# Latent attention: queries and keys projected already turned, head by head

### What does this kernel compute?

```
q = (rms_norm(c_q) @ w_uq)            # 256 -> 8 heads x (64 plain + 32 rotary)
kv = rms_norm(c_kv) @ w_ukv           # 128 -> 8 heads x (64 key + 64 value)
q_rope, k_rope = axial_rope(...)      # latent tokens only; k_rope is shared by all heads
k = concat([k_nope, broadcast(k_rope)])
out = softmax(q k^T / sqrt(96)) v     # context queries read context keys; last layer: latent queries only
```

### What was edited?

The weights of a head become the stationary operand and the latents stream past, so that a head's queries, or two heads' keys, come out with features on the partitions and up to 512 tokens along the bank. For queries the weights are laid out on the host with 128 columns per head: 64 plain, 32 rotary and the 32 rotary again with their halves exchanged. VectorE multiplies the 64 rotary rows in PSUM by rows of cosines and sines (a new load), adds the two halves back into PSUM, and ScalarE and VectorE split the result. Values are projected as before, two tiles to a bank. The shared rotary keys are turned once per layer, split into head 0's rows, and copied to heads 1 to 3 by DMA; the second group keeps them. All eight banks form one ring. VectorE's rotation of the shared keys moves behind its split of the weights.

```diff
+HEAD_W = 2 * MLA_NOPE
+
+
+def latent_weights(kit, l, q, g):
+
+
+    QW, KVW = HG * HEAD_W, HG * (MLA_NOPE + MLA_V)
+    uq_raw, ukv_raw = kit.at("uq_raw", [P, 2, QW], (187, 130)[g]), kit.at("ukv_raw", [P, KVW], (191, 199.5)[g])
+    w_raw = kit.sig("lat_w_raw", 16)
+    q.dma_start(uq_raw[:], kit.io["mla_w_uq"][l, g].rearrange("(t p) n -> p t n", p=P)).then_inc(w_raw.sem, 16)
+    q.dma_start(ukv_raw[:], kit.io["mla_w_ukv"][l, g]).then_inc(w_raw.sem, 16)
...
+    makes = []
+    for g in range(HEAD_GROUPS):
+        first = [("k", g, p, c) for c in range(3) for p in range(HG // 2)] + [("v", g, t, 0) for t in range(0, ALL_TILES, 2)]
+        queries = [("q", g, h, c) for h in range(HG) for c in range(3 if context_too else 2)]
+        if g == 0:
+            first[2:2] = [("kr", g, 0, c) for c in range(3)]
+        while first or queries:
+            makes += first[:1] + queries[:1]
+            first, queries = first[1:], queries[1:]
...
-            def stage(g, t):
-                b = t % 2
-                act.wait_ge(made.sem, made[(g, t)])
-                at = tiles.index((g, t))
-                if at >= 2:
-                    act.wait_ge(turned.sem, turned[tiles[at - 2]])
-                if t in q_tiles:
-                    q = ps[:, b, 0:QW].rearrange("p (h e) -> p h e", h=HG)
-                    w = MLA_NOPE if t < LAT_TILES else MLA_QK
-                    act.activation(q_st[:, b, :, 0:w], q[:, :, 0:w], ACT.Copy)
-                kv = ps[:, 2 + b, 0:KVW].rearrange("p (h e) -> p h e", h=HG)
-                act.activation(k_st[:, b, :, 0:MLA_NOPE], kv[:, :, 0:MLA_NOPE], ACT.Copy)
-                act.activation(vh[:, t], kv[:, :, MLA_NOPE:], ACT.Copy).then_inc(staged_a.sem, 1)
...
-            def turn_hi(g, t):
-                b = t % 2
-                act.wait_ge(turned.sem, turned[(g, t)])
-                cols = slice(t * P, (t + 1) * P)
-                if t in q_tiles:
-                    act.activation(qh[:, :, cols], ps[0:MLA_QK, 4 + b, :].rearrange("p (h c) -> p h c", h=HG), ACT.Copy)
-                act.activation(kh[:, :, cols], ps[0:MLA_QK, 6 + b, :].rearrange("p (h c) -> p h c", h=HG),
-                               ACT.Copy).then_inc(t_hi.sem, 1)
+            def high(m):
+                kind, g, i, c = m
+                bank = make_bank(m)
+                if kind == "v":
+                    act.wait_ge(made.sem, made[m])
+                    act.activation(vh[:, i:i + 2], bank.rearrange("p (t h e) -> p t h e", t=2, h=HG), ACT.Copy).then_inc(m_hi.sem, 1)
+                    return
+                cols, n = span(c)
+                if kind == "q":
+                    act.wait_ge(roped.sem, roped[m]) if c < 2 else act.wait_ge(made.sem, made[m])
+                    act.activation(qh[:, i, cols], bank[0:MLA_QK, 0:n], ACT.Copy).then_inc(m_hi.sem, 1)
+                elif kind == "kr":
+                    act.wait_ge(made.sem, made[m])
+                    act.activation(kh[MLA_NOPE:MLA_QK, 0, cols], bank[MLA_NOPE:MLA_QK, 0:n], ACT.Copy).then_inc(m_hi.sem, 1)
+                else:
+                    act.wait_ge(made.sem, made[m])
+                    for s in range(2):
+                        last = act.activation(kh[0:MLA_NOPE, 2 * i + s, cols], bank[s * MLA_NOPE:(s + 1) * MLA_NOPE, 0:n], ACT.Copy)
+                    last.then_inc(m_hi.sem, 1)
...
-                    pool.tensor_copy(k_st[:, t % 2, :, MLA_NOPE:], bcast(kr[:, t, :], 1, HG)).then_inc(k_roped.sem, 1)
+                if g == 0:
+                    pool.wait_ge(lo_d.sem, lo_d[("kr", 0, 0, 2)])
+                    for h in range(1, HG):
+                        for parts_ in (kh, kl):
+                            pool.dma_start(parts_[MLA_NOPE:MLA_QK, h, :], parts_[MLA_NOPE:MLA_QK, 0, :]).then_inc(kr_spread.sem, 16)
...
-                if t < LAT_TILES:
-                    q = ps[:, b, 0:QW].rearrange("p (h e) -> p h e", h=HG)[:, :, MLA_NOPE:]
-                    dve.tensor_tensor(q_st[:, b, :, MLA_NOPE:], q, bcast(rope[:, t, 0, :], 1, HG), ALU.mult)
-                    sin = bcast(rope[:, t, 1, :], 1, HG)
-                    link(dve, swap_halves(dve, halves(rt[:, b]), halves(q), halves(sin)))
-                    dve.tensor_tensor(q_st[:, b, :, MLA_NOPE:], q_st[:, b, :, MLA_NOPE:], rt[:, b], ALU.add).then_inc(q_roped.sem, 1)
-                else:
-                    dve.tensor_copy(mx[:, b, 0:1], kit.ones[:, 0:1]).then_inc(q_roped.sem, 1)
-                kv = ps[:, 2 + b, 0:KVW].rearrange("p (h e) -> p h e", h=HG)
-                dve.tensor_tensor(vl[:, t], kv[:, :, MLA_NOPE:], vh[:, t].bitcast(F32), ALU.subtract).then_inc(v_split.sem, 1)
...
+            def low(m):
+                kind, g, i, c = m
+                bank = make_bank(m)
+                if kind == "k":
+                    cols, n = span(c)
+                    dve.wait_ge(m_hi.sem, m_hi[m])
+                    for s in range(2):
+                        last = dve.tensor_tensor(kl[0:MLA_NOPE, 2 * i + s, cols], bank[s * MLA_NOPE:(s + 1) * MLA_NOPE, 0:n],
+                                                 kh[0:MLA_NOPE, 2 * i + s, cols].bitcast(F32), ALU.subtract)
+                    last.then_inc(lo_d.sem, 1)
+                    return
+                if kind == "v":
+                    dve.wait_ge(m_hi.sem, m_hi[m])
+                    dve.tensor_tensor(vl[:, i:i + 2], bank.rearrange("p (t h e) -> p t h e", t=2, h=HG), vh[:, i:i + 2].bitcast(F32),
+                                      ALU.subtract).then_inc(lo_d.sem, 1)
+                    return
+                cols, n = span(c)
+                rows = slice(0, MLA_QK)
+                out, hi = (ql, qh)
+                if kind == "kr":
+                    rows = slice(MLA_NOPE, MLA_QK)
+                    out, hi = (kl, kh)
+                dve.wait_ge(m_hi.sem, m_hi[m])
+                dve.tensor_tensor(out[rows, i, cols], bank[rows, 0:n], hi[rows, i, cols].bitcast(F32), ALU.subtract).then_inc(lo_d.sem, 1)
+
+            def rotate(m):
+
+                _, g, h, c = m
+                bank = make_bank(m)
+                cols, n = span(c)
+                rows, other = slice(MLA_NOPE, MLA_QK), slice(MLA_QK, P)
+                dve.wait_ge(made.sem, made[m])
+                if h == 0 and c == 0:
+                    dve.wait_ge(rot_in.sem, rot_in[g])
+                link(dve, dve.tensor_tensor(rt[MLA_NOPE:P, :], bank[MLA_NOPE:P, :], rot[MLA_NOPE:P, cols], ALU.mult))
+                dve.tensor_tensor(bank[rows, :], rt[rows, :], rt[other, :], ALU.add).then_inc(roped.sem, 1)
...
-            def make(g, t):
-                b = t % 2
-                at = tiles.index((g, t))
-                if at >= 2:
-                    pe.wait_ge(q_roped.sem, q_roped[tiles[at - 2]])
-                    pe.wait_ge(v_split.sem, v_split[tiles[at - 2]])
-                cols = slice(t * P, (t + 1) * P)
-                if t in q_tiles:
+            def make(m):
+                kind, g, i, c = m
+                bank = make_bank(m)
+                at = makes.index(m)
+                if at >= M_RING:
+                    past = makes[at - M_RING]
+                    pe.wait_ge(lo_d.sem, lo_d[past])
+                if kind == "kr":
+                    t0, n = GROUPS[c]
+                    pe.wait_ge(kr_ready.sem, kr_ready["kr"])
+                    for t in range(n):
+                        wide = kr_wide[:, t0 + t:t0 + t + KR_AHEAD + 1, :].rearrange("p t n -> p (t n)")
+                        last = pe.transpose(bank[0:MLA_QK, t * P:(t + 1) * P], wide, kit.ident[:])
+                elif kind == "v":
+                    for t in range(2):
+                        cols = slice((i + t) * P, (i + t + 1) * P)
+                        last = three_pass(pe, bank[:, t * HG * MLA_V:(t + 1) * HG * MLA_V], [a[:, 2, cols] for a in (ch, cl)],
+                                          [a[:, HG * MLA_NOPE:] for a in (ukvh, ukvl)], True, True)
+                elif kind == "k":
+                    cols, n = span(c)
+                    last = three_pass(pe, bank[:, 0:n], [a[:, i * P:(i + 1) * P] for a in (ukvh, ukvl)],
+                                      [a[:, 2, cols] for a in (ch, cl)], True, True)
+                else:
+                    cols, n = span(c)
                     for k in range(2):
-                        three_pass(pe, ps[:, b, 0:QW], [a[:, k, cols] for a in (ch, cl)], [a[:, k] for a in (uqh, uql)],
-                                   k == 0, k == 1)
-                three_pass(pe, ps[:, 2 + b, 0:KVW], [a[:, 2, cols] for a in (ch, cl)], [a[:] for a in (ukvh, ukvl)],
-                           True, True).then_inc(made.sem, 1)
-
-            def turn(g, t):
-                b = t % 2
-                at = tiles.index((g, t))
-                pe.wait_ge(staged_a.sem, staged_a[(g, t)])
-                pe.wait_ge(q_roped.sem, q_roped[(g, t)])
-                pe.wait_ge(k_roped.sem, k_roped[(g, t)])
-                if at >= 2:
```

(196 more changed lines are left out.)

### What does the profiler show before the change?

One profiled execution on the slowest core, in us unless ns is written; L12 is line 12 of the kernel. 1 busy time (PEld: TensorE's weight loads), 2 busy tenths in 40 slices (PEclk: granted clock), 3 DMA queues, 4 the chain that ended last, 5 costly groups with the idle time before them and its releaser, 6 DMA issues. The chain is left out here.

```text
span 3982.1 us, 53330 instructions
## 1 busy us (share of the span) xinstructions
PE 3653.1 (92%) x19652; PEld 3080.0 (77%) x19652; DVE 2195.1 (55%) x4010; ACT 1447.7 (36%) x2941; POOL 1098.1 (28%) x963
## 2 busy tenths in 40 slices
PE   7979996989779899999999899969897889999997
PEld 3668996877667688888888679958786768888886
DVE  5468436766676444444444583367676554544554
ACT  3341125766623522222222412257573252222222
POOL 1121120111100054454554421201110005544554
PEclk8989977999889999999999899779998999999999
DMA  5245200010234110111111162000104311111111
GB/s 204 103 167 184 82 4 30 8 39 1 86 119 161 43 37 27 42 42 42 42 32 32 70 208 69 4 27 6 38 7 164 148 43 43 53 53 42 48 52 52
DMA packets 151495, 263.95 MB, mean 66 GB/s; under 512 B 8616, under 2 KB 120377, under 8 KB 148890
## 3 DMA queue, kind: packets, MB, share of 16 engines
q1 hardware_dynamic: 141628, 211.33, 15.9%
q0 software_dynamic: 5776, 44.04, 2.8%
q10 hardware_dynamic: 3920, 6.29, 0.5%
HBM read 228.05 MB, written 33.59 MB: 66 GB/s over the span
## 5 line engine op out<-in xcount | busy, mean ns | idle before, releaser
L2860 POOL TENSOR_TENSOR x<-x,mlp_tmp 128x512 f32<-128x512 f32 x576 | 785.5, 1396 | 1324.0 <-DVE mlp_tmp L2841 1318.9
L2841 DVE TENSOR_TENSOR mlp_tmp<-psum,gate 128x512 f32<-128x512 f32 x576 | 391.6, 688 | 273.3 <-POOL x L2860 194.7
L152 PE MATMUL psum<-act_hi,w_hi 128*128 128x512 f32 (+1 forms) x1280 | 472.7, 369 | 14.4 <-DVE w_lo L2819 14.4
L153 PE MATMUL psum<-act_lo,w_hi 128*128 128x512 f32 (+1 forms) x1280 | 472.1, 369 | 0.0
L154 PE MATMUL psum<-act_hi,w_lo 128*128 128x512 f32 (+1 forms) x1280 | 472.0, 369 | 0.0
L152 PE MATMUL psum<-w_hi,hidden_hi 128*128 128x512 f32 x1152 | 449.9, 391 | 0.0
L153 PE MATMUL psum<-w_lo,hidden_hi 128*128 128x512 f32 x1152 | 448.5, 389 | 0.0
L154 PE MATMUL psum<-w_hi,hidden_lo 128*128 128x512 f32 x1152 | 448.3, 389 | 0.0
L2833 DVE TENSOR_TENSOR hidden_lo<-square,hidden_hi 128x512 fp32r<-128x512 f32 x160 | 102.3, 639 | 592.0 <-ACT hidden_hi L2805 592.0
L2797 ACT ACTIVATE relu<-psum 128x512 f32<-128x512 f32 x160 | 88.8, 555 | 666.4 <-PE psum L154 666.4
L1811 DVE TENSOR_REDUCE att_max<-psum 128x1 f32<-128x512 f32 (+2 forms) x272 | 217.8, 801 | 182.1 <-PE psum L154 182.0
(11 more groups left out here) (365 smaller groups left out, 8101.4 us busy)
## 6 DMA issues: line engine op xcount, KB each, us to landing
w_raw<-in_mlp_w SPq DMA_DIRECT2D x128, 512.0 KB, 3.8
side_w<-in_w_ada SPq DMA_DIRECT2D x40, 1024.0 KB, 6.4
w_raw<-in_w_in SPq DMA_DIRECT2D x32, 512.0 KB, 4.8
hy_ahead<-in_hy_ahead POOLq DMA_DIRECT2D x8, 2048.0 KB, 12.1
open_tab<-in_hy_ahead POOLq DMA_DIRECT2D x8, 1024.0 KB, 13.5
spec_scratch<-open_staged SPq DMA_DIRECT2D x16, 512.0 KB, 2.7
hy_spec<-spec_scratch SPq DMA_DIRECT2D x16, 512.0 KB, 3.6
hy_back<-in_hy_back POOLq DMA_DIRECT2D x2, 4096.0 KB, 29.4
```

What stands on the lines that cost most here:

```text
L152: pe.matmul(out, lhs[0], rhs[0], start=start, stop=False)
L153: pe.matmul(out, lhs[0], rhs[1], start=False, stop=False)
L2841: dve.tensor_tensor(tmp[:, j % 2, :], ps[:, 4 + j % 4, :], gate[:, int(t >= LAT_TILES), 512 * h:512 * h + 512], ALU.mult).then_inc(gated.s ...
L2860: pool.tensor_tensor(a, a, tmp[:, j % 2, :], ALU.add).then_inc(added.sem, 1)
```

### How fast was the old version?

| what | us |
|---|---|
| median of 3 runs | 3979.78 (3978.28 to 3980.43) |
| profiled execution, its own time | 3983.89 |
| its span in the profile | 3982.1 |
| TensorE busy in the span | 3653.1 (92%) |
| VectorE busy | 2195.1 (55%) |
| ScalarE busy | 1447.7 (36%) |

### Faster or slower?

New time over old: 1.0053, so slower.

| kernel | median us | runs | ratio to before, 95% interval |
|---|---|---|---|
| before | 3979.78 (3976.07 to 3982.06) | 5 | |
| changed | 4000.92 (3996.25 to 4003.96) | 5 | 1.0053 (1.0038 to 1.0068) |

The change costs 21 us. The profiled execution of the changed kernel took 3999.27 us, its span is 3997.5 us. The first fence gives stretches of the first projection stage and of the start of its scores (length, busy us of PE, PEld, DVE, ACT, POOL with instructions, granted clock, DMA share, GB/s).

What follows compares the result with a forecast made beforehand. VectorE was to bound the four projection stages at about their old length; stage changes of +1, 0, +1.5 and 0 us plus half a microsecond for wider weights made +3 us, so 3983 us, range 3972 to 3999.

Steps and rivals of the forecast that it cites:

- TensorE relieved by 3 to 4 us a stage: In each projection stage, TensorE's passes and transposes of about 26 us become about 22 us, plus one for rotary keys.
- VectorE becoming the limit: In the projection stages, VectorE's new work of 27.3 us sets the pace, at about the old length.
- one slot of 0.60 us per 512-column operation: VectorE in the projection stages: each 512-column operation takes 0.60 us whatever the number of partitions, giving 27.3 us of work.
- the four stages at +3 us together: Projection stages at +1, 0, +1.5 and 0 us, with half a microsecond for wider weights, +3 us together.
- Wider weights at half a microsecond in all: Wider query weights, laid out with more columns per head, were to add half a microsecond to the kernel.
- The rival with its 4008 us: TensorE at half clock in parts of the stage, idle longer before scores: 7 us a stage, 4008 us; chance of slower 0.23.
- ScalarE and the copies of the rotary keys off the path: In the projection stages, ScalarE has less to do and the DMA copies of rotary keys land within the stage.

### Why was the prediction wrong?

- The main cause: after the change VectorE sets the pace of the four projection stages and has more to do than TensorE had before, since most of its 512-column operations take a slot of about 0.72 us and not 0.60. The stages took 149.5 us together instead of 134.5 (means of two traces each), 15.0 of the 21 us. With the rotation's two operations left out, the stages fell to 108.2 us and the kernel to 3955.0 us, below the 3979.3 us of before measured beside it.
- TensorE relieved by 3 to 4 us a stage, and VectorE becoming the limit: right. Without the rotation TensorE is full at full clock in the middle of the first stage; its passes take 24.3 us from first to last, against 29.5 before, and the stage 29.2 instead of 35.1 us. The saving was real, rather larger than forecast, and lay behind VectorE.
- The step that failed: VectorE's work was put at one slot of 0.60 us per 512-column operation, whatever the number of partitions, 27.3 us in the first stage, and the four stages at +3 us together. First rotation to last low part took 31.8 us. The count of operations was right and the slot was mis-sized: 0.69 to 0.75 us where an operation begins at another partition than the one before, which the new order makes most of them do (rotation at row 64, keys at 0 and at 64, queries at 0). The number of partitions did not matter, as forecast (0.60 to 0.63 us with 64, 96 and 128); the first one did. The slot of 0.60 had been read from two operations that both start at partition 0. With the rotation and every second head's key part moved to start at partition 0 those slots fell to 0.60 to 0.61 (only the add, which needs the multiply's result, stayed at 0.71), first rotation to last low part to 29.2 us, the stages to 137.6 us and the kernel from 3998.7 to 3990.1 us. That sum of stages is 3.1 us above before, where the sum with slots of 0.60 had put it; most of the other 8 us that this kernel still lay above before were in its attentions (696.0 us).
- The Trainium skill, in "VectorE: DVE Perf Modes", section "Two Vector instructions with no wait between them", says that an instruction is held until all earlier ones are finished if an input starts in another group of 32 partitions than the first input that the last instruction to read that memory took from it, or the output in another than the last output written there. By that rule, the trace agrees: a sum written at row 64 is followed after 0.61 us by the rotary keys' part, also at row 64, and after 0.73 us by one that starts at row 0.
- Wider weights at half a microsecond in all: they don't show in the stages. From ScalarE's copy of the query weights to TensorE's first projection it is 3.49 us instead of 3.10 in the first stage, but VectorE's first rotation comes 7.6 us after that copy, on the mean of two traces, before and after alike. The 15 us lie behind it: first rotation to last low part took 118.8 us in the four stages instead of 103.9.
- The rival with its 4008 us, that TensorE falls to half clock (1.2 GHz) and is idle longer before the scores, had been given too little weight. Its first half hardly came true: in the body of the first stage the clock stayed at 1.00, and it fell for 3.4 us in the third stage of one trace of two, which was 0.2 us longer than in the other. Its second half did, and the sum had put it at nothing. Before the scores of the first attention TensorE was idle for 6.5 us instead of 2.5, and each attention of two traces began at half clock (first exponential 4.85 us after the first score), where before three of eight began at full clock (3.29 us). In the first 30 us of the four attentions together the clock was at half for 46 and 57 us, before for 46 and 27, and the attentions took 694.5 us instead of 689.2, means of two traces each: some 5 us, less surely than the rest. With 20 passes that nobody reads put into that wait three of four attentions began at full clock, 33 us were at half, and the attentions took 688.1 us; but the kernel's ratio to before, 1.0045, can't be told from 1.0055.
- ScalarE and the copies of the rotary keys off the path: right. No wait of TensorE at the end of the stage names them; the first score comes 0.05 us after VectorE's last low part.

### What carries over to other kernels?

Work that is moved off the engine that sets the pace is only worth the distance to the next engine, here 0.5 us in 5, and the next engine's bill has to be made with slots read between operations of the kind and order that the new code has. On VectorE keep operations that follow each other on the same starting partition where the order is free. And an engine that gets done early may begin the next stage at a lower clock, so that its idle time is not without a price.

### What was not expected of the hardware?

- In the changed kernel's first stage VectorE's slot of a 512-element float32 operation is 0.60 to 0.63 us where the next one has the same starting partitions, and 0.69 to 0.75 us where it has others; for 256 elements 0.33 and 0.42 to 0.46. Where multiply and add both start at partition 0, and the add needs the product, it is 0.70 to 0.72. Waits on a semaphore that was already reached don't lengthen it: values and queries, each behind such a wait, follow each other in 0.59 to 0.63 us.
- In the kernel before, TensorE began the scores at half clock, or fell to it within 0.3 us, in three of four attentions after an idle 2.5 us and in two of four after 1.4 us; after 4.7 to 7.2 us, in the changed kernel, in eight of eight. The scatter between executions of the kernel before, 6 us in the attentions of two traces, goes with the time at half clock, 46 against 27 us in their first 30 us.
